# Applying the inverse norms of x to the projected slots instead of to x, with x and w_ada loaded in four turns

**Trace summary.** The page is one execution under the profiler, slowest core; times in us unless marked ns, Lnnn a source line. Parts: engine busy times, 40 slices in busy tenths (PEclk is TensorE's granted clock), DMA queues, the critical chain, the costliest instruction groups (busy, mean ns, idle before and its releaser), DMA issues.

```text
span 564.8 us, 10568 instructions; the slowest of 8 cores (557.2 to 564.8 us)
## 1 busy us (share of the span) xinstructions
PE 473.8 (84%) x4314; PEld 381.4 (68%) x4314; DVE 360.3 (64%) x620; ACT 213.2 (38%) x460; POOL 218.6 (39%) x298
## 2 busy tenths in 40 slices
PE   0379999999999975488878998779898899999973
PEld 0146789899999954355546786667686777668851
DVE  3487464665738149676738687898889644274543
ACT  4444473333243214346413552355543312222211
POOL 0030047444444011000089704994499489600000
PEclk9989999999999989689968998899999999999995
DMA  8999312534342270511202321011103303003000
GB/s 242 301 305 299 126 39 76 160 120 158 107 118 79 80 226 13 164 32 30 55 2 75 103 66 29 2 30 30 30 1 108 118 2 113 2 1 114 3 2 37
DMA packets 23969, 50.80 MB, mean 90 GB/s; under 512 B 2032, under 2 KB 13808, under 8 KB 23920
## 3 DMA queue, kind: packets, MB, share of 16 engines
q1 hardware_dynamic: 23920, 50.12, 28.0%
HBM read 44.34 MB, written 5.77 MB: 89 GB/s over the span
## 4 chain that ended last, share of the span: by engine, by line
PE 31%; DVE 16%; POOL 7%; issue 3%; ACT 2%; DVEq 0%; POOLq 0%; ACTq 0%
PE PS L1648 5%; POOL XS L1181 3%; POOL TMP L1179 3%; PE PS L1247 3%; PE PS L1392 2%; PE PS L1657 2%; PE PS L1913 2%; DVE INV L1195 2%; DVE MX L1309 2%; PE PS L1635 2%; PE PS L1371 2%; DVE INV L1315 1%; PE PS L928 1%; PE PS L1120 1%; PE PS L1073 1%
## 5 line engine op out<-in xcount | busy, mean ns | idle before, releaser
L718 PE MATMUL PS<-HH,SPLIT 128*128 128x390 f32 x528 | 105.5, 330 | 2.2 <-ACT HH L369 1.1
L718 PEld LDWEIGHTS PS<-HH,SPLIT 128*128 128x128 f32 x528 | 86.4, 191 | 7.5 <-issue 7.2
L1181 POOL TENSOR_TENSOR XS<-XS,TMP 128x31 f32<-128x31 f32 (+15 forms) x124 | 74.6, 602 | 9.7
L1179 POOL TENSOR_TENSOR TMP<-NT,XS 128x31 f32<-128x31 f32 (+15 forms) x124 | 69.0, 556 | 9.7
L299 POOL TENSOR_TENSOR SPLIT<-WR,SPLIT 128x1024 fp32r<-128x1024 f32 x11 | 27.0, 2455 | 105.8 <-ACT SPLIT L355 105.8
L1574 DVE TENSOR_TENSOR PLACE<-PS,RH 128x512 f32<-128x512 f32 (+1 forms) x60 | 37.1, 633 | 37.2 <-PE PS L1648 37.1
L718 PE MATMUL PS<-HL,SPLIT 128*128 128x390 f32 (+1 forms) x264 | 57.3, 326 | 0.9 <-DVE HL L573 0.9
L597 DVE SCALAR_TENSOR_TENSOR X<-PS,PRM,X 128x128 f32<-128x128 f32 x72 | 19.4, 343 | 45.4 <-ACT X L393 45.4
L1648 PE MATMUL PS<-PLACE 128*128 128x128 f32 x288 | 43.3, 292 | 2.0 <-DVE PLACE L1574 2.0
L718 PEld LDWEIGHTS PS<-HL,SPLIT 128*128 128x128 f32 x264 | 43.3, 190 | 1.5 <-DVE HL L573 1.5
L608 DVE RECIPROCAL X<-X 128x1024 f32<-128x1024 f32 (+1 forms) x6 | 36.1, 6012 | 12.6 <-ACT X L403 12.6
(11 more groups left out here) (268 smaller groups left out, 1030.0 us busy)
## 6 DMA issues: line engine op xcount, KB each, us to landing
WR<-in_w_slots SPq DMA_DIRECT2D x19, 512.0 KB, 6.2
LEFT<-in_w_ada SPq DMA_DIRECT2D x24, 256.0 KB, 9.0
keys<-X SPq DMA_DIRECT2D x8, 576.0 KB, 4.0
KR<-keys SPq DMA_DIRECT2D x12, 384.0 KB, 3.6
X<-in_xt SPq DMA_DIRECT2D x8, 520.0 KB, 9.7
RSTD<-in_w_ada SPq DMA_DIRECT2D x4, 512.0 KB, 5.1
LEFT<-in_w_ada SPq DMA_DIRECT2D x4, 512.0 KB, 4.6
SA<-in_w_slots SPq DMA_DIRECT2D x8, 256.0 KB, 3.7
```

Source lines behind the costliest of these rows:

```text
L718: m = pe.matmul(PS[:, slot_banks(n) + b, 0:hi - lo], w[:, n % 2, k, :], h[:, k, lo:hi], start=(k == 0 and term == 0), stop=(k == KD - 1 an ...
L1179: link(pool.tensor_tensor(t, NT[:, j + 1:32, j].unsqueeze(2).broadcast_to((P, low, left)), XS[:, j, 0:left].unsqueeze(1).broadcast_to((P, ...
L1181: step = pool.tensor_tensor(XS[:, j + 1:32, 0:left], XS[:, j + 1:32, 0:left], t, ALU.add)
```

**Timings so far.**

- median of 3 timed runs: 566.49 us (563.28 to 592.83)
- profiled execution, its own time: 566.65 us
- its span on the slowest core: 564.8 us
- cores' spans: 557.2 to 564.8 us
- PE busy over the span: 473.8 us (84%)
- DVE busy over the span: 360.3 us (64%)
- ACT / POOL busy: 213.2 / 218.6 us
- DMA, 20 to 50 us: 302 to 307 GB/s
- PE busy in 100 to 200 us: 99.25 of 100 us
- DVE busy in 100 to 200 us: 57.65 of 100 us

**Reference program.**

```python
mod = einsum('bd,de->be', silu(c), w_ada) + b_ada
shift, scale, gate = split(mod, 3)
h = rms_norm(x, g_pre) * (1.0 + scale) + shift      # x is (1024 tokens, 1024)
proj = einsum('btd,dp->btp', h, w_in)
q, k, v, g_att, rwkv_in, g_rwkv = split(proj)
y_att = axial_gqa_attention(q, k, v)                # q, k normed, rotated
rwkv_in = taps[0] * before + taps[1] * rwkv_in + taps[2] * after   # neighbours in time, zero outside
r, kr, vr, wd, ad = split(rwkv_in)
y_rwkv = bidir_rwkv7(r, kr, vr, wd, ad)             # keys kr * k_k are made unit vectors per head
out = concat(y_att * silu(g_att), y_rwkv * silu(g_rwkv)) @ w_out
x = x + gate * rms_norm(out, g_post)
```

**Modification.** x is no longer multiplied by its inverse norms. h's parts are made from x times the per-channel scale AM alone, and the shift BM stands in two further columns of h (1,042 instead of 1,040), so one result column of each slot is the slot's product with the shift. VectorE multiplies every slot's result by the inverse norms on its way from PSUM to SBUF (`scaled`); the shift's product is added as a bias, through the centre tap with the three taps' sum, and taken from halo columns that do not exist. The shift and the copies of k and v then read SBUF, and the PSUM banks are free when `scaled` is done. x and w_ada are loaded in four turns of two x tiles and one quarter of w_ada; the sum of squares is built up meanwhile and summed and spread after the last turn. The own tokens' copy of h is made by GpSimd in four operations.

```diff
 SyncE:
-for k in range(KD):
-    sp.dma_start(X[:, k, :], xt[k * P:(k + 1) * P, :]).then_inc(s_x[k], 16)
 for part in range(PARTS):
+    for k in range(part * K_OF_PART, (part + 1) * K_OF_PART):
+        sp.dma_start(X[:, k, :], xt[k * P:(k + 1) * P, :]).then_inc(s_x[k], 16)
...
 ScalarE:
-    act.activation(X[:, k], X[:, k], ACT.Identity, scale=AM[:, k:k + 1], bias=BM[:, k:k + 1]).then_inc(a_h, 1)
-    act.activation(HH[:, k], X[:, k], ACT.Copy).then_inc(a_hh, 1)
+    act.activation(HH[:, k, 0:XW], X[:, k], ACT.Copy, scale=AM[:, k:k + 1]).then_inc(a_hh, 1)
...
 def centre(n, dst):
-    act.wait_ge(p_mm, n + 1)
+    act.wait_ge(d_y, n + 1)
...
+    act.activation(dst.rearrange("p (c n) -> p c n", n=CH), chunks_of_slot, ACT.Identity, scale=prm("tap_c", n), bias=BIAS[:, 1:2]).then_inc(a_cen, 1)
...
 VectorE:
-        dve.tensor_tensor(X[:, k], X[:, k], RSTD[:, :], ALU.mult).then_inc(d_xn, 1)
...
+def scaled(n):
+    dve.wait_ge(p_mm, n + 1)
...
+    dve.tensor_copy(BIAS[:, 0:1], PS[:, b + 2, XW - 780:XW - 779]).then_inc(d_bias, 1)
+    if n == 0:
+        dve.wait_ge(a_rc, len(QUADS_SPREAD))
+    dve.tensor_tensor(SCALED[:, 0:780]..., PS[:, b:b + 2, 0:390], RSTD[:, 0:780]..., ALU.mult)
+    dve.tensor_tensor(SCALED[:, 780:XW], PS[:, b + 2, 0:XW - 780], RSTD[:, 780:XW], ALU.mult).then_inc(d_raw, 1)
...
+        dve.tensor_scalar(BIAS[:, 1:2], BIAS[:, 0:1], TAPS[:, n:n + 1], None, ALU.mult)
...
+    dve.scalar_tensor_tensor(out=ends, in0=GONE..., scalar=BIAS[:, 0:1], in1=ends, op0=ALU.mult, op1=ALU.add).then_inc(d_y, 1)
 def shift(n, dst):
-    src = lambda c: PS[:, b + c // 3, (c % 3) * HALO:(c % 3 + 1) * HALO]
+    src = lambda c: SCALED[:, c * HALO:(c + 1) * HALO]
 for n in range(SHIFTED):
+    scaled(n)
     shift(n, RANKS if n == 0 else (KB if n % 2 else VB)[p % 2])
     if n >= 2 and n % 2 == 0:
         unit_key((n - 2) // 2)
...
 TensorE:
     if n >= 2:
         pe.wait_ge(g_wl, n + 1)
-        pe.wait_ge(d_conv, n - 1)
+        pe.wait_ge(d_y, n - 1)
...
+for part in range(PARTS - 1):
+    for u, (n, k) in enumerate((n, part * K_OF_PART + k) for k in range(K_OF_PART) for n in range(2)):
+        slot(n, [k])
+        for row in range(2 * u, 2 * u + 2):
+            modulation_rows(part + 1, row)
+    modulations_turned(part + 1)
+norms_summed()
+slot(0, [KD - 2])
+slot(1, [KD - 2])
+norms_spread(0)
+slot(0, [KD - 1])
+norms_spread(1)
+slot(1, [KD - 1])
```

More of the change, by code:

```diff
@@ L150, in project @@
         X = sb("X", [P, KD, XW])
-        HH, HL = sb("HH", [P, KD, XW], F32R), sb("HL", [P, KD, XW], F32R)
+        XE = XW + 2
+        HH, HL = sb("HH", [P, KD, XE], F32R), sb("HL", [P, KD, XE], F32R)
         WRING = 3
@@ L160, in project @@
         AM, BM = sb("AM", [P, KD]), sb("BM", [P, KD])
+        TAPS, GONE, BIAS = sb("TAPS", [P, SHIFTED]), sb("GONE", [P, 2 * NP]), sb("BIAS", [P, 2])
         PARTS = 4
@@ L170, in project @@
         CB = LEFT[:, in_left * D + XW:][:, 0:KD * 32].rearrange("p (k n) -> p k n", k=KD)
-        MODS = SCRATCH[:, 0:HALF]
+        MODS = LEFT[:, in_left * D + XW + KD * 32:][:, 0:HALF]
+        SCALED = SCRATCH[:, :]
         flat = X[:, :, :].rearrange("p a b -> p (a b)")
@@ L190, in project @@
         g_one, a_c, d_c = sem("ones_ready"), sem("c_tanh"), sem("c_silu")
-        a_sq, d_sq, p_sq, a_rs, d_rs, p_rs, a_rc, d_xn = (sem(n) for n in (
-            "x_squares", "squares_added", "squares_summed", "x_norms", "inverse_x_norms", "inverse_norms_spread", "inverse_norms_taken", "x_normed"))
+        a_sq, d_sq, p_sq, a_rs, d_rs, p_rs, a_rc = (sem(n) for n in (
+            "x_squares", "squares_added", "squares_summed", "x_norms", "inverse_x_norms", "inverse_norms_spread", "inverse_norms_taken"))
+        d_bias, d_raw, d_y, d_taps, g_ho = (sem(n) for n in ("slot_bias", "slot_by_norms", "slot_scaled", "taps_summed", "own_h_ready"))
         s_ident, s_blocks, d_sum = sem("identity_loaded"), sem("other_masks_loaded"), sem("mod_sums")
         d_cb, p_ada, a_mods, p_mod, d_mod = sem("c_spread"), sem("mod_rows"), sem("mod_rows_taken"), sem("mod_turned"), sem("mod_ready")
-        a_h, d_hm, d_h, a_hh, d_hl, a_ho = (sem(n) for n in ("h_by_act", "h_by_dve", "h_ready", "h_hi_ready", "h_lo_ready", "own_h_ready"))
+        a_hh, d_hl = sem("h_hi_ready"), sem("h_lo_ready")
         a_wh, g_wl, p_mm, p_own = sem("w_hi_ready"), sem("w_lo_ready"), sem("slot_projected"), sem("own_slot_projected")
@@ L237, in _ @@
                         sp.dma_start(WA[part * KD + k].rearrange("p (s n) -> p s n", s=2), rows).then_inc(s_ada[part * KD + k], 16)
-                    for n in range(part * 2 // (PARTS // 2), min((part + 1) * 2 // (PARTS // 2), 2)):
-                        sp.dma_start(WR[:, n], w_slots[n]).then_inc(s_w[n], 16)
+                    if part == 0:
+                        sp.dma_start(CST[:, 0:P], consts[:, 0:P]).then_inc(s_ident, 16)
+                        for n in range(2):
+                            sp.dma_start(WR[:, n], w_slots[n]).then_inc(s_w[n], 16)
                 sp.dma_start(CST[:, P:KEPT], consts[:, P:KEPT]).then_inc(s_blocks, 16)
@@ L317, in _ @@
                 pool.memset(VA[:, :, :, HD:P], 2.0).then_inc(g_one, 1)
+                pool.wait_ge(d_hl, KD)
+                of_own = lambda a: a[:, :, XW - HALO:XW].bitcast(F32)
+                pool.tensor_tensor(HO, of_own(HH), of_own(HL), ALU.add).then_inc(g_ho, 1)
+                pool.wait_ge(g_ho, 1)
+                pool.wait_ge(a_rc, len(QUADS_SPREAD))
+                pool.tensor_tensor(HO, HO, RSTD[:, XW - HALO:XW].unsqueeze(1).broadcast_to((P, KD, HALO)), ALU.mult).then_inc(g_ho, 1)
+                pool.wait_ge(g_ho, 2)
+                pool.tensor_tensor(HO, HO, BM[:, :].unsqueeze(2).broadcast_to((P, KD, HALO)), ALU.add).then_inc(g_ho, 1)
+                pool.wait_ge(g_ho, 3)
+                ends, here = HO[:, :, 0:HALO:HALO - 1], prms("halo", 2 * (NP - 1), 2).unsqueeze(1).broadcast_to((P, KD, 2))
+                pool.tensor_tensor(ends, ends, here, ALU.mult).then_inc(g_ho, 1)
                 pool.wait_ge(a_wd, 1)
@@ L339, in _, with squared @@
                 act.activation(CACT[:, :], prms("c", 0, KD), ACT.Tanh, scale=0.5).then_inc(a_c, 1)
-                for k in range(KD):
+                def squared(k):
                     act.wait_ge(s_x[k], 16)
@@ L344, in _, with norms_taken @@
                     act.activation(SQX[k % 2] if k else SUMSQ, X[:, k], ACT.Square).then_inc(a_sq, 1)
[L346 to L349, removed]
+                def norms_taken(turn):
+                    act.wait_ge(p_rs, turn + 1)
+                    for u, j in enumerate(QUADS_SPREAD[turn]):
+                        last = act.activation(RSTD[:, quad(j)], PS[:, 7 - u, 0:QUAD], ACT.Copy)
+                    last.then_inc(a_rc, 1)
                 def high(n):
@@ L361, in modulations @@
                     act.activation(MODS[0:HD, of_part(part)], PS[0:HD, 6, of_part(part)], ACT.Copy).then_inc(a_mods, 1)
-                def modulate(k):
-                    act.wait_ge(d_xn, k + 1)
-                    act.activation(X[:, k], X[:, k], ACT.Identity, scale=AM[:, k:k + 1], bias=BM[:, k:k + 1]).then_inc(a_h, 1)
                 def h_high(k):
-                    act.wait_ge(d_h, k + 1)
-                    act.activation(HH[:, k], X[:, k], ACT.Copy).then_inc(a_hh, 1)
+                    act.activation(HH[:, k, 0:XW], X[:, k], ACT.Copy, scale=AM[:, k:k + 1]).then_inc(a_hh, 1)
                 for part in range(PARTS):
+                    ks = slice(part * K_OF_PART, (part + 1) * K_OF_PART)
+                    for k in range(ks.start, ks.stop):
+                        squared(k)
                     modulations(part)
@@ L373, in _ @@
                         high(0)
+                    if part == PARTS - 1:
+                        act.wait_ge(p_sq, 1)
+                        act.activation(RS4, PS[:, 6, 0:QUAD], ACT.Sqrt, scale=1.0 / D, bias=prm("eps_norm")).then_inc(a_rs, 1)
                     act.wait_ge(d_mod, part + 1)
-                    first, end = part * K_OF_PART, (part + 1) * K_OF_PART
-                    modulate(first + 1)
-                    for k in range(first, end, 2):
+                    act.activation(HH[:, ks, XW:XE], BM[:, ks].unsqueeze(2).broadcast_to((P, K_OF_PART, 2)), ACT.Copy)
+                    for k in range(ks.start, ks.stop):
                         h_high(k)
[L379 to L384, removed]
+                    if part == 0:
+                        high(1)
+                for turn in range(len(QUADS_SPREAD)):
+                    norms_taken(turn)
+                chunks_of_slot = SCALED.rearrange("p (c n) -> p c n", n=HALO)[:, :, 1:CH + 1]
                 def centre(n, dst):
-                    act.wait_ge(p_mm, n + 1)
+                    act.wait_ge(d_y, n + 1)
                     act.wait_ge(d_hl, KD)
[L389 to L394, removed]
```

(93 more changed lines are left out.)

22 lines of the change are left out of this document (8 added, 14 removed).

**Forecast.** Loads at 300 GB/s were to set the pace until about 57 us, then TensorE until 195 us. 566.5 - 3 (front gain) + 5.4 (stalls in three pairs) = 569, taken to 568 us; range 558 to 576.

**Effect.** Slower: a run takes 13.1% more time than it did.

The kernel with the change takes 639.58 us (median of 4 runs, 637.56 to 647.31) against 565.88 us before: a ratio of 1.131 (95% interval 1.126 to 1.136), about 74 us slower. The forecast of 568 us, with 558 to 576 as its range, missed.

A forecast was written before the change was run, and what follows sets the result against it.

The forecast's parts named there:

- the stall per pair of heads: Between V slots and the next keys' norms: 1.8 us of new stall in each of three pairs, 5.4 us.
- the front: Loading and first slots: last modulations turned near 51 us, slot 1 ending near 64, 10 us sooner; 3 us kept.
- The chain to the first keys' norms: VectorE's scaling, shifting and centring of slots 0 and 1, before slot 2: norms near 81.5 us against 84.7 before.
- The scaling: VectorE's multiplication of each slot off PSUM: about 1.8 us per slot, twice in the chain, half hidden behind ScalarE's weight copy.
- The longer chain by itself: VectorE's chain from one V slot to the next keys, lengthened by scaling: 5.4 us over three pairs.
- The shift from SBUF: VectorE's shift reading SBUF rather than PSUM, in each pair's chain: gives back perhaps 0.8 us twice.
- The strongest way to the other side: Faster shifts from SBUF make pair stalls vanish, and 6 to 8 us of front gain stay: 559 us; no separate chance.
- The tail: After the last slots: the later copies of k and v hide behind weight loads; no cost counted.

**Why the prediction was wrong.**

The forecast was 568 us, hardly slower; the kernel takes 639.6 us, 13% more. The step that failed is the stall per pair of heads, put at 1.8 us: it measured 13 us. A smaller one is the front, forecast to end 10 us sooner, which ended later. A slot below is a block of 128 weight columns, projected over all tokens; slots 1 to 8 are keys and values in turn, so a pair is two slots.

**What the loss is.** The main cause is that VectorE and GpSimd now stand in each other's way. The shift's 16 operations per slot used to read one input in PSUM and one in SBUF; the change makes them read two in SBUF, and adds a halo correction that does so too. Such an operation did not run while GpSimd's tensor operation was under way: a correction of 16 columns began at 118.08 us and ended at 120.30, with GpSimd's operation ending at 120.26; it takes 0.24 us when GpSimd is idle. From 80 to 265 us the left shift's operations take 610 ns on average and the right shift's 429, against 343 before. The numbers that show it best come from the kernel before the change: with the shift made to read SBUF by a copy on ScalarE it takes 621.9 us, and the same kernel with most of GpSimd's work cut 571.9 us, 50 us less. 41.5 us of that lie between the start of slot 2 and the end of slot 10 (162.0 and 120.5 us); some 10 lie in the second stage, where GpSimd's work was the same in both and the granted clock 0.88 against 0.93, and what lowered it there is not shown. In the changed kernel itself, the stretch from slot 2 to the end of slot 10 falls from 179.8 to 138.1 us when GpSimd's work is cut (117.3 before the change), and with the scaled result kept in PSUM the whole falls to 603.7 us.

The Trainium skill, in "SBUF — State Buffer", section "Who interferes with whom", says: "A DVE instruction with two SBUF inputs contends with a GpSimd instruction that reads SBUF". The trace agrees, by the figures above; and the operations with one input in PSUM kept 343 ns beside the same GpSimd work, and the reciprocal, with one input in SBUF, kept its 6.55 us.

**The path it takes.** The held operations lie in the one chain that had no slack: from a values' slot over its shift, the reciprocal and the unit keys to the next keys' shift and squares. TensorE waits at the end of that chain: 27.7 us before the norms and 12.8 us before the turned values, 40.5 us where it was 1.2 us. The rest of the 62.5 us of that stretch, 23 us, is TensorE's own slower work, 139.1 us busy for the matmuls that took 116.1: after a wait of 4.7 us the granted clock was 0.50 for the next 5 us, its 1.2 GHz level, then 1.00 again. Before the change it was 1.00 throughout from 100 to 200 us. The Trainium skill describes the pattern in "TensorE: Matmul & The Clock Gate", section "HAM oscillation — how this bites in real kernels": a wait in each round makes the next round start at the low clock. The trace agrees, with 13 matmuls in 5 us after the wait and 33 in the next 5.

**Step by step.**

- *The front was to save 10 us: last modulations turned near 51 us, slot 1 done near 64.* Wrong: slot 1 was done at 82.6 us, and at 74.5 before the change. The first slot did start at 21.1 us in place of 35.4, near the forecast 18. But each further part took 16.8 us (36.4, 53.2, 70.0), and slot 2 starts at 85.2 us, 9.7 us later than before. In that, TensorE waits 1.8 us for the high and 0.7 us for the low part of h at each turn, and after each such wait runs at the low clock: eight matmuls of w_ada rows at 58.84 take 1.92 us, eight at 65.90 take 1.06. Where the clock did not fall, on core 7 of the kernel with GpSimd's work cut, such a turn took 14.2 us. The same four blocks and eight rows took 11.3 us before (50.4 to 61.6), with almost no wait. The forecast took DMA for the limit of a turn, when it was TensorE, with four blocks, eight rows of w_ada and two waits in each.
- *The chain to the first keys' norms was to end near 81.5 us, 3 us sooner than before.* Wrong by 28 us: 109.7 us. The front is some 18 us of it (the norms were spread at 81.6 us, not 63.8) and the held operations another 10: slot 0's halo correction and left shift took 2.0 and 4.3 us beside GpSimd's low parts of the weights, its right shift 8.1 beside GpSimd's new operations for the own tokens' h, and the three took 0.24, 2.19 and 2.20 us with GpSimd's work cut. Slot 1's own shift, done at 106.3 us, did not come last: ScalarE was loading a table and turning the ranks from 101.9 to 108.2 us, as it did from 76.8 to 83.2 before, and took the squares only then.
- *Each of three pairs was to stall 1.8 us.* The place was right, the slack of half a microsecond too, the size was not: from norms to norms it is 38.8 to 39.4 us in place of 26.3, 13 us per pair. With GpSimd's work cut it is 28.9 to 31.4 us. The sum priced each of VectorE's operations by itself and never asked what GpSimd does meanwhile.
- *The scaling was to cost 1.8 us per slot.* Right where nothing holds it: 98.92 to 100.57 us, 1.65. Held, it is 3.6 (116.67 to 120.30).
- *The longer chain by itself.* Mis-sized: a plain pass of VectorE over each slot, added to the kernel before, makes it 577.5 us, 12 us slower, where 5.4 were summed for it. Per pair the sum was near: 28.5 us from norms to norms in place of 26.3, so 2.2 us against 1.8. It adds 7.2 us of wait at the four norms (7.4, less 0.2), and the rest is not taken apart here.
- *The shift from SBUF was to give back 0.8 us.* Wrong in sign, and no row stood behind it. With GpSimd's work cut it takes 346 ns per operation against 343 from PSUM; with GpSimd busy it is the loss.
- *The strongest way to the other side, 559 us, rested on faster shifts from SBUF*, and like the sum it left out what GpSimd does meanwhile.
- *The tail hides behind weight loads.* Right: from the norms after slot 10 to the second stage it is 36.6 us, 37.4 before, with 1.7 us of wait for weights in place of 3.8.

**The sum that the runs give.** Slot 2 to the end of slot 10: 41.7 us with GpSimd's work, 20.8 us that stay without it; 9.7 us in the front; 1.3 us elsewhere. That is 73.5 us, by single profiled executions. The 20.8 us are put down to the longer chain and the clock that it costs: the plain pass on the old kernel shows 9.6 of them in the same stretch (126.8 in place of 117.3), and the other 11 are not taken apart. The two kernels with GpSimd's work cut also spare GpSimd's own time; no run cut it in the kernel before alone, but there TensorE waited 1.2 us in all in that stretch, so there was little to spare.

**What to carry to other kernels.**

Before an operand is moved from PSUM to SBUF, count the inputs of each VectorE operation that will read it: with a second input in SBUF it could not run beside GpSimd's tensor operations here, and its price was the rest of GpSimd's operation, whatever its own length (0.24 us became 2.22). Price it at that, and look for the chain that has no slack, since there the held time becomes a wait of TensorE, and low clock comes on top: here 23 us for 39 us of added waits. An earlier start of work that is cut into short turns, with waits in each, can end later than a late start: here the first slot began 14 us sooner and slot 2 began 9.7 us later.

**What the runs showed that was not expected.**

A correction of 16 columns that takes 0.24 us alone took up to 2.22 us. The holding goes both ways: with the scaled result in PSUM, GpSimd's product for the gates (L313, usually 1.89 us) took 2.88 us when it met VectorE's product of two SBUF tiles. And the clock's share is large: of the 62.5 us lost between slots 2 and 10, 23 are not waits but the slower matmuls behind them.
